# Decoder trunk on one core: low parts moved out of the memory attention and the norm, bias rows made inside the last experts, the attention difference on GpSimd

### What is the reference?

```python
def diff_attention(q, k, v, lq1, lk1, lq2, lk2, subln_g, rel_bias, lambda_init):
    ...
    lam = exp(sum(lq1 * lk1)) - exp(sum(lq2 * lk2)) + lambda_init
    for blk in range(S // Q_BLOCK):
        ...
        s = jnp.einsum('nbhqd,nbhkd->nbhqk', qb, kb).astype(f32) * scale
        bias = rel_bias[t5_bucket(q_pos, k_pos)].astype(f32).transpose(2, 0, 1)
        s = jnp.where(k_pos[None, :] <= q_pos[:, None], s + bias, -jnp.inf)
        p = jax.nn.softmax(s, axis=-1)
        o = jnp.einsum('bhqk,bhkd->bhqd', p[0] - lam * p[1], vh[:, :, :end].astype(f32))
    ...
    o = rmsnorm(o, subln_g) * (1.0 - lambda_init)

def reference(...):
    for i in range(DEPTH):
        hn = rmsnorm(h, norm_mix_g[i])
        ...
        mo = memory_attention(q_mem, kv[:, :, 0], kv[:, :, 1])
        h = h + jnp.concatenate([tok, mo], axis=-1) @ w_out[i]
        h = h + hier_moe(rmsnorm(h, norm_ffn_g[i]), w_group[i], w_router[i], w_exp1[i], w_exp3[i], w_exp2[i])
    return rmsnorm(h, final_norm_g)
```

### What does the change do?

- First layer: of the four low parts of the joined rows (`cat`), only the first stays on GpSimd within the memory attention; VectorE makes the other three behind it, in both layers. The high part of the output unit 2 moves from ahead of the memory attention into it, its low part behind it; in the second layer the low part of output unit 2 moves behind the memory attention too.
- The relative-bias rows (six products, their evictions and writes) and the sums for lambda move from behind the experts into the last six experts of the first layer. The last expert's down product goes to other PSUM banks (0 and 1) than the one before it.
- The low parts of all three ring units of the next layer are made by GpSimd right behind the experts, ahead of the norm; before, two came behind the norm's rows.
- In the attention GpSimd takes the difference of the two weightings (a ratio, a scaling and a sum) and the multiplication of the sub-norm; VectorE keeps scores, maximum (negated in the same instruction), reciprocal and squares. The score buffers become four, the sub-norm's input two, and turning and values come one step later.

```diff
+BIAS_STEP = NE - 6
...
-        mx, nmx, rsum, rec, ratio = sm(2, 2), sm(2, 2), sm(2, 2), sm(4, 2), sm(1)
+        mx, nmx, rsum, rec, ratio = sm(2, 2), sm(2, 2), sm(4, 2), sm(4, 2), sm(2)
...
+                          hflat[:, 768:768 + D])]
...
-        Osb = hflat[:, 3072:3840].rearrange("p (h d) -> p h d", h=HEADS)
+        Osb = [place.rearrange("p (h d) -> p h d", h=HEADS) for place in (hflat[:, 3072:3840], expw[:, 1, 0:768])]
+        Osq = expw[:, 1, 1024:1792].rearrange("p (h d) -> p h d", h=HEADS)
...
-            def low_cat(L, j):
-                pair = slice(2 * j, 2 * j + 2)
-                pool.wait_ge(cat_high, j + 1 + CAT_PAIRS * L)
+            def low_cat(L):
+                pair = slice(0, 2)
+                pool.wait_ge(cat_high, 1 + CAT_PAIRS * L)
                 pool.tensor_tensor(cat_lo[:, pair, :], cat[:, pair, :], cat_hi[:, pair, :].bitcast(F32),
-                                  ALU.subtract).then_inc(cat_lows, 1)
+                                  ALU.subtract).then_inc(cat_low0, 1)
...
-            for n in range(OUTA + 1, INB):
-                low(n)
-                if n == OUTA + 2:
-                    for j in range(CAT_PAIRS):
-                        low_cat(0, j)
+            low(OUTA + 1)
+            low_cat(0)
+            pool.wait_ge(m_oev, MS)
+            low(OUTA + 2)
+            low(OUTA + 3)
             up_low_part(0, 0)
             powers(2)
             expert_rows(0)
-            low(INB)
+            for n in range(INB, INB + RING):
+                low(n)
             overflow_rows(0)
             powers(3)
-            low(INB + 1)
-            low(INB + 2)
 
             pool.wait_ge(b_in, 16)
             pool.affine_select(out=bias, in_=bias, compare_op=ALU.is_ge, fill=NEG, base=P,
                                pattern=[[0, HEADS], [-1, NEAR]], channel_multiplier=1).then_inc(b_mask, 1)
             for n in range(INB + RING, OUTB + 1):
                 low(n)
-            for b in range(NT):
+            def subnorm(b):
                 pool.wait_ge(d_ms, b + 1)
+                if b >= 1:
+                    pool.wait_ge(d_ot, 2 * b)
                 pool.tensor_tensor(orstd, ossq, mhalf[:, 0:HEADS], ALU.pow).then_inc(d_rs, 1)
-                if b in (1, 2):
-                    low(OUTB + b)
-            for j in range(CAT_PAIRS):
-                low_cat(1, j)
+                pool.wait_ge(d_rs, b + 1)
+                pool.tensor_tensor(On, Osb[b % 2], orstd.unsqueeze(2).to_broadcast([P, HEADS, P]), ALU.mult).then_inc(d_on, 1)
+
+            def weights(i):
+                b, hd = STEPS[i]
+                nk, e = (b + 1) * P, E[i % 4]
+                pool.wait_ge(d_rec, i + 1)
+                pool.tensor_tensor(ratio[:, 0:1], rec[:, i % 4, 1:2], rsum[:, i % 4, 0:1], ALU.mult).then_inc(d_ratio, 1)
+                pool.wait_ge(d_ratio, i + 1)
+                pool.tensor_scalar(e[:, 1, 0:nk], e[:, 1, 0:nk], ratio[:, 0:1], neglam, ALU.mult, ALU.mult).then_inc(d_scaled, 1)
+                pool.wait_ge(d_scaled, i + 1)
+                pool.tensor_tensor(e[:, 0, 0:nk], e[:, 0, 0:nk], e[:, 1, 0:nk], ALU.add).then_inc(d_p, 1)
+
+            for i in range(len(STEPS)):
+                weights(i)
+                if i % HEADS == 3 and i > HEADS:
+                    subnorm(i // HEADS - 1)
+                if i == 3 * HEADS + 2:
+                    low(OUTB + 1)
+            subnorm(NT - 1)
+            low_cat(1)
+            pool.wait_ge(m_oev, 2 * MS)
+            low(OUTB + 2)
             low(OUTB + 3)
...
+            def lambda_exp():
                 act.wait_ge(l_sum, 1)
                 act.activation(lexp, lsum, ACT.Exp).then_inc(l_exp, 1)
 
-                for hd in range(HEADS):
-                    act.wait_ge(b_mm, hd + 1)
-                    act.activation(relrows[:, hd, :], bank(hd % 2)[:, 0:REVLEN], ACT.Copy).then_inc(b_ev, 1)
-                    act.wait_ge(b_ev, hd + 1)
-                    act.dma_start(rel_d[hd, :, :], relrows[:, hd, :]).then_inc(b_out, 16)
+            def relative_bias(hd):
+
+                act.wait_ge(b_mm, hd + 1)
+                act.activation(relrows[:, hd, :], bank(3)[:, 0:REVLEN], ACT.Copy).then_inc(b_ev, 1)
+                act.wait_ge(b_ev, hd + 1)
+                act.dma_start(rel_d[hd, :, :], relrows[:, hd, :]).then_inc(b_out, 16)
...
+                    if i == 2 + done and L == 0:
+                        high(OUTA + 2)
...
-                    if hd == 0 and i > 0:
-                        act.wait_ge(d_on, i // HEADS)
-                    act.activation(Osb[:, hd, :], bank(5)[:, 0:P], ACT.Copy, scale=rec[:, i % 4, 0:1]).then_inc(d_oev, 1)
...
-                for i in range(n + 2):
+                for i in range(n + 3):
...
+                    if 2 <= i <= n + 1:
+                        turned(i - 2)
+                    if i >= 3:
+                        result(i - 3)
+                        if (i - 3) % HEADS == 4 and i - 3 > HEADS:
+                            block_out((i - 3) // HEADS - 1)
...
+                    if L == 0 and e == BIAS_STEP - 1:
+                        lambda_exp()
+                    if L == 0 and e >= BIAS_STEP:
+                        relative_bias(e - BIAS_STEP)
...
-            high(OUTA + 2)
             memory_attention(0)
             high(OUTA + 3)
...
-            relative_bias()
-            overflow(0)
             for n in range(1, RING):
                 high(INB + n)
+            overflow(0)
             norm(3, lambda t: act.wait_ge(c_done, t + 1), lambda t: xs[:, t, :])
...
+            def squares_of(b):
+                O = Osb[b % 2]
                 dve.wait_ge(d_oev, HEADS * (b + 1))
                 if b >= 1:
-                    dve.wait_ge(d_ot, 2 * b)
-                link(dve.tensor_tensor(On, Osb, Osb, ALU.mult))
-                link(dve.tensor_reduce(ossq, On, AXX, ALU.add))
+                    dve.wait_ge(d_on, b)
+                link(dve.tensor_tensor(Osq, O, O, ALU.mult))
+                link(dve.tensor_reduce(ossq, Osq, AXX, ALU.add))
                 dve.tensor_scalar(ossq, ossq, 1.0 / P, EPS, ALU.mult, ALU.add).then_inc(d_ms, 1)
-                dve.wait_ge(d_rs, b + 1)
-                dve.tensor_tensor(On, Osb, orstd.unsqueeze(2).to_broadcast([P, HEADS, P]), ALU.mult).then_inc(d_on, 1)
...
+            def low_cats(L):
+                for j in range(1, CAT_PAIRS):
+                    pair = slice(2 * j, 2 * j + 2)
+                    dve.wait_ge(cat_high, j + 1 + CAT_PAIRS * L)
+                    dve.tensor_tensor(cat_lo[:, pair, :], cat[:, pair, :], cat_hi[:, pair, :].bitcast(F32), ALU.subtract
+                                      ).then_inc(cat_lows, 1)
...
+                    if L == 0 and e == BIAS_STEP - 2:
+                        lambda_sums()
+                    if L == 0 and e == NE - 1:
+                        lambda_values()
...
                     link(last)
-                    link(dve.tensor_reduce(mx[:, s, :], E[i % 3][:, :, 0:nk], AXX, ALU.max))
-                    dve.tensor_scalar(nmx[:, s, :], mx[:, s, :], -1.0, None, ALU.mult).then_inc(d_nmx, 1)
+                    dve.tensor_reduce(nmx[:, s, :], E[i % 4][:, :, 0:nk], AXX, ALU.max, negate=True).then_inc(d_nmx, 1)
...
-                    link(dve.reciprocal(rec[:, i % 4, :], rsum[:, s, :]))
-                    link(dve.scalar_tensor_tensor(ratio, rec[:, i % 4, 1:2], neglam, rsum[:, s, 0:1], ALU.mult, ALU.mult))
-                    dve.scalar_tensor_tensor(e[:, 0, 0:nk], e[:, 1, 0:nk], ratio, e[:, 0, 0:nk],
-                                             ALU.mult, ALU.add).then_inc(d_p, 1)
+                    dve.reciprocal(rec[:, i % 4, :], rsum[:, i % 4, :]).then_inc(d_rec, 1)
 
                 n = len(STEPS)
                 dve.wait_ge(b_mask, 1)
@@ -1410,8 +1446,8 @@
                         scores(i)
                     if i >= 1:
                         weights(i - 1)
-                    if i % HEADS == 2 and i > HEADS:
-                        subnorm(i // HEADS - 1)
+                    if i % HEADS == 3 and i > HEADS:
+                        squares_of(i // HEADS - 1)
...
+                    if j < 2:
+                        pe.wait_ge(cat_low0, 1 + L)
+                    else:
+                        pe.wait_ge(cat_lows, j // 2 + (CAT_PAIRS - 1) * L)
...
+                    down_tile(e % 2, 6 if e < NE - 1 else 0).then_inc(e_down, 1)
...
                     if i == 0:
                         queries()
-                    if i >= 2:
-                        values(i - 2)
-                    if 1 <= i <= n:
-                        turn(i - 1)
-                    if i % HEADS == 4 and i > HEADS:
-                        turn_out(i // HEADS - 1)
+                    if i >= 3:
+                        values(i - 3)
+                    if 2 <= i <= n + 1:
+                        turn(i - 2)
+                    if i % HEADS == 0 and i > HEADS:
+                        turn_out(i // HEADS - 2)
```

(60 more changed lines are left out.)

16 lines of the change are left out of this document (2 added, 14 removed).

### What did one profiled run look like?

One profiled execution on the slowest core, in us unless ns is written; L12 is line 12 of the kernel. 1 busy time (PEld: TensorE's weight loads), 2 busy tenths in 40 slices (PEclk: granted clock), 3 DMA queues, 4 the chain that ended last, 5 costly groups with the idle time before them and its releaser, 6 DMA issues.

```text
span 1011.2 us, 10365 instructions
## 1 busy us (share of the span) xinstructions
PE 837.6 (83%) x3928; PEld 609.9 (60%) x3928; DVE 465.9 (46%) x721; ACT 475.8 (47%) x696; POOL 388.2 (38%) x187
## 2 busy tenths in 40 slices
PE   4899999599659999993499999776799389999970
PEld 3666666277447676761377896544478367676740
DVE  1658567614445554433500005887613545554416
ACT  4445566633235565644313225765622146666621
POOL 2510022514045767543623440022332145767532
PEclk9899999699869999996599999875799779999995
DMA  7331225110738999967125222000010749999826
GB/s 281 112 138 61 89 68 212 50 64 0 264 126 300 344 365 354 374 233 273 31 84 208 84 84 83 1 1 1 1 63 5 298 165 348 346 376 361 318 91 249
DMA packets 35666, 174.57 MB, mean 173 GB/s; under 512 B 8320, under 2 KB 10016, under 8 KB 19360
## 3 DMA queue, kind: packets, MB, share of 16 engines
q1 hardware_dynamic: 23600, 152.10, 40.3%
q0 software_dynamic: 9984, 19.13, 5.4%
q10 hardware_dynamic: 2032, 2.67, 0.8%
HBM read 164.82 MB, written 24.25 MB: 187 GB/s over the span
## 4 chain that ended last, share of the span: by engine, by line
PE 68%; DVE 11%; DMA 7%; ACT 5%; issue 4%; POOL 4%; SPq 0%; DVEq 0%; POOLq 0%; PEldq 0%; ACTq 0%
PE ps L1484 35%; PE ps L1770 18%; PE ps L1682 7%; DMA ring<-in_units 4%; PE ps L1732 3%; POOL ring_low L496 2%; DMA arena<-expert_rows 1%; DVE small L1391 1%; PE ps L1497 1%; DVE expw L1187 1%; ACT ring_high L704 1%; DMA xs_all<-xs_rows,small 1%; PE ps L1636 1%; DVE h L1359 1%; POOL hnT_low L508 1%
## 5 line engine op out<-in xcount | busy, mean ns | idle before, releaser
L496 POOL TENSOR_TENSOR ring_low<-ring,ring_high 128x2048 fp32r<-128x2048 f32 (+1 forms) x22 | 99.3, 4518 | 110.0 <-ACT ring_high L704 109.9
L1484 PE MATMUL ps<-expw,memT 128*128 128x512 f32 (+1 forms) x288 | 122.7, 570 | 3.2 <-ACT arena L936 2.9
L1484 PE MATMUL ps<-expw_low,ring_high 128*96 128x512 f32 (+1 forms) x256 | 105.8, 413 | 10.7 <-issue 8.1
L1484 PE MATMUL ps<-hnT_low,ring_high 128*96 128x512 f32 (+1 forms) x256 | 101.0, 394 | 0.0
L1484 PE MATMUL ps<-expw_low,ring_low 128*96 128x512 f32 (+1 forms) x256 | 100.9, 394 | 0.0
L704 ACT ACTIVATE ring_high<-ring 128x2048 fp32r<-128x2048 f32 (+1 forms) x27 | 48.1, 1784 | 91.6 <-DMA ring<-in_units 90.3
L1770 PE MATMUL ps<-ring_high,arena_low 128*128 128x512 f32 x240 | 81.7, 409 | 2.8 <-DVE arena_low L1289 2.8
L1484 PEld LDWEIGHTS ps<-expw,memT 128*128 128x128 f32 x288 | 52.2, 190 | 51.2 <-issue 50.4
L540 POOL TENSOR_TENSOR expw_low<-expw,arena_low 128x2048 fp32r<-128x2048 f32 x12 | 61.8, 5153 | 37.7 <-ACT arena_low L684 37.7
L1770 PE MATMUL ps<-expw_low,arena_low 128*128 128x512 f32 x176 | 71.6, 407 | 0.0
L1770 PE MATMUL ps<-arena_low 128*128 128x512 f32 x192 | 65.6, 414 | 4.7 <-DVE arena_low L1289 4.7
(11 more groups left out here) (249 smaller groups left out, 1876.5 us busy)
## 6 DMA issues: line engine op xcount, KB each, us to landing
expw<-in_experts SPq DMA_DIRECT2D x76, 1024.0 KB, 9.6
ring<-in_units SPq DMA_DIRECT2D x29, 1024.0 KB, 4.8
ring<-in_experts SPq DMA_DIRECT2D x20, 1024.0 KB, 9.7
arena<-expert_rows SPq DMA_DIRECT2D x16, 512.0 KB, 7.4
xs_rows<-arena SPq DMA_DIRECT2D x8, 512.0 KB, 11.8
h<-in_x SPq DMA_DIRECT2D x4, 512.0 KB, 10.4
expw<-in_units SPq DMA_DIRECT2D x2, 1024.0 KB, 7.8
out<-xs_all SPq DMA_DIRECT2D x4, 512.0 KB, 2.6
```

The source lines that it names most:

```text
L496: pool.tensor_tensor(part(ring_lo, n), part(ring, n), part(ring_hi, n).bitcast(F32), ALU.subtract).then_inc(unit_lo, 1)
L1484: ins = mm(dst, lhsT, rhs, start=(k == 0), stop=(k == len(pairs) - 1))
```

### How long did it take before?

| | us |
|---|---|
| median of three runs | 1009.59 |
| lowest, highest | 1007.98, 1009.69 |
| the profiled execution | 1013.28 |
| its span | 1011.2 |

### What did the forecast say?

The prediction took VectorE to bound the attention and the change to act in four stretches where TensorE is not full; -8, -3, -15 and -3 made -29 us, 28 counted: 981.5 us, range 965 to 996 us.

### Did it help?

Change in run time: -0.95%.

The changed kernel took 1000.34 us (median of five runs, 998.91 to 1002.26) against 1009.69 us before: ratio 0.9905, 95% interval 0.9883 to 0.9928. It is faster, by 9 us and not by 28. The profiled executions have spans of 998.2 and 1011.2 us.

What follows compares the result with a forecast made beforehand.

Steps and rivals of the forecast that it cites:

- VectorE bounds the attention, so taking the difference from it gains 8 us over 24 steps: Attention: VectorE, 3.17 us a step in the first block, falls to about 2.2 without difference and two small operations: -8 us.
- the rival: Attention: GpSimd's three dependent operations need over 4 us a step, bound it and lose 20 us, 1015 us; slower given 0.04.
- the forecast 15: Attention as a whole: -8 for the steps, -6 sub-norms, -3 one stall, 2 given back by a deeper pipeline; sum -15 us.
- 6 us for the sub-norms: Attention: three sub-norms stop VectorE 4.4 us each, GpSimd wait included; half of it leaves: -6 us.
- 3 for one stall less: Attention: one of two stalls by unit parts (4.08 us) goes: -3 us.
- The bias products cost 4 us in the experts: Last six experts: six bias products, about 4 us at the full clock, move where TensorE has no gap: +4 us.
- Experts and norm give 3 us net: Experts and norm: +4 us for the bias products against -7 us behind the experts, so -3 us net.
- 7 us coming back behind the experts: Norm's last two low parts fall from 6.83 to about 3 us and bias writes leave the row loads' way: -7 us.
- The first memory attention gives 8 us: First memory attention: 4 us for the long stall, 1 us for each of three short ones, 1 us for the high part: -8.
- the long stall: First memory attention: VectorE's multiplication by the reciprocals, 4.70 us beside GpSimd's low parts where the next took 0.69; 4 us gained.
- a gain of 1 us: First memory attention: ScalarE's high part moves from in front of the attention into it, taken as 1 us gained.
- The second memory attention gives 3 us, for three short stalls fewer: Second memory attention: three short stalls fewer, -3 us.

### Why was the prediction wrong?

**Main cause of the measured outcome.** The gain of 9 us (ratio 0.9905) comes from the attention part of the change, and in it from all but the difference of the weightings: VectorE no longer waits for GpSimd's power at a sub-norm and no longer multiplies there, a second buffer takes the next block's results, the negated maximum saves an operation, one of the two units' low parts leaves the stretch, and a fourth score buffer lets turning and values come a step later. The attention part alone on the old kernel measured 0.9912 of before. With the difference put back on VectorE and all else kept, the kernel measured 0.9884 and the attention took 70.7 us, against 72.8 with the difference on GpSimd and 79.6 before. How much each of those parts gives of the 8.9 us between 79.6 and 70.7 was not measured one by one, so that the sub-norms carry most of it is read and not shown. In VectorE's timelines of these two kernels, three stops of 4.5 us at the sub-norms became 2.1 us each (7.2 us less), and one stall of 3.05 us beside a low part is gone; against that, two tiny operations beside GpSimd's share of the sub-norm last 1.3 and 1.4 us instead of 0.2.

**"VectorE bounds the attention, so taking the difference from it gains 8 us over 24 steps": this step failed, and it is the largest term of the miss.** With the difference put back on VectorE the attention took 70.7 us, with it on GpSimd 72.8 (71.3 to 72.8 in four kernels with the same attention code): the term of 8 us was worth nothing. That VectorE was the bound was read rightly (68 of 79.6 us busy). But the sum booked only what leaves VectorE. On GpSimd the same work is three operations in a chain, 0.19, 0.77 and 1.27 us at 512 columns where VectorE needed 0.22 and 0.75, and they share GpSimd's in-order queue with the sub-norm (1.35 and 1.47 us) and a unit's low part (4.50 us). Beside a sub-norm GpSimd worked 12 us without a gap. With GpSimd's scaling left out, the attention took 65.8 us, 7.0 less; with the low part moved behind it, 68.7, 4.1 less. The prediction had named GpSimd's three operations as the rival, but only as one that bounds every step at over 4 us, which its own rate does not give: three times 512 columns at 2.2 ns make 3.4 us, and the first of the three works on one column. The chain took 2.4 us at 512 columns and 2.0 at 384, and it held up part of the steps only, because other work stood in the same queue. The attention as a whole gave 6.8 us of the forecast 15; the other terms, 6 us for the sub-norms and 3 for one stall less, fit the 7.2 and 3.05 us read above.

**"The bias products cost 4 us in the experts": the direction was right, the size too small.** The prediction took about 4 us for six products at the full clock; each cost TensorE 0.91 us there, 5.5 in all. With them behind the experts again the experts took 172.0 us instead of 177.8, 5.7 less. From before to after the experts grew by only 4.7 us, probably because the last expert's product no longer waits 1.43 us for ScalarE to empty its banks; that part of the edit was not run alone.

**"Experts and norm give 3 us net": wrong in sign.** The forecast had 7 us coming back behind the experts; 2.1 came (42.3 to 40.2 us). The low parts at the norm's end fell from 6.83 to 2.46 us as forecast. What was not asked is what GpSimd's low parts would meet at their new place: VectorE's first addition of expert rows, which lasted 6.95 us instead of 1.28. With two of the three low parts put back to the old place, the stretch took 39.5 us against 40.2: the move is worth nothing, and what came back, 42.3 to 39.5 us, came with the bias products and their writes gone from there. The Trainium skill, "SBUF — State Buffer", section "Who interferes with whom", says that a VectorE instruction with two SBUF inputs contends with a GpSimd instruction that reads SBUF, and that the order of issue decides which of them blocks. By that rule, the addition had to stop just as the subtraction did, and the trace agrees: 6.95 us instead of 1.28. It ended 1.1 us after the last of GpSimd's three low parts, though by their length of 4.5 us only the second was running when it began.

**"The first memory attention gives 8 us": 2.6 came.** Half of the long stall stayed (2.51 of 4.70 us), since one unit's low part still runs there. Of the three short stalls beside the joined rows' low parts (1.84, 2.06 and 1.84 us where 0.69 is free) one stayed at 1.84, since the first of these low parts stays where it was. ScalarE's high part, 1.94 us in the middle of the steps, was booked as a gain of 1 us; it opened a gap of 2.1 us on TensorE, behind which its granted clock was at the lower of its two levels (0.55 of full speed on average from 200 to 210 us, against 1.00 before). How long the clock stayed low differed from trace to trace. In the changed kernel the first products of the projection still took 0.63 us each and the projection with what follows took 77.0 us; in the kernel with two of the three ring low parts put back behind the norm, which is the same program up to there and has the same gap, they took 0.39 and the stretch 75.0. TensorE's timelines, first of the changed kernel, then of that one:

```profile
207.64 0.63 PE L1719 MATMUL ps<-ring_low,expw_low 128*128 128x512 f32 x1
```
```profile
207.22 0.39 PE L1720 MATMUL ps<-ring_low,expw_low 128*128 128x512 f32 x1
```

Six traced kernels share this part of the program: in four that stretch took 74.8 to 75.1 us, like before, and in two 76.6 and 77.0. So the +1.9 us are not a steady cost of the change. Moving the high part alone was not tried.

**"The second memory attention gives 3 us, for three short stalls fewer": the size came out, mostly by luck.** It gave 3.5 us. But with the attention part alone, where VectorE's multiplications still lasted 1.83, 1.84 and 2.01 us beside the joined rows' low parts, the stretch had already fallen by 2.1 us, from 30.2 to 28.1: the last sub-norm's stop lies in this stretch and shrank as the other three did, which the sum did not book here. The low parts account for the other 1.4 us at most.

The terms as measured, -2.6, +2.6, -6.8 and -3.5, sum to -10.3 us; the forecast's were -8, -3, -15 and -3. The rest of the 13 us between the two profiled spans is the sum of the other stretches (-1.1, +1.9, -1.2 and -2.4), which scatter by as much between traces of the same code; the medians differ by 9.35 us.

### What carries over to other kernels?

Work that moves from a saturated engine to an idle one must be priced on the new engine, at its rate, as a chain, and together with all that already stands in its in-order queue; an engine that was idle 84% of a stretch became the bound for the 12 us round a block's end. A long GpSimd operation with SBUF operands must be placed where VectorE does none of the operations listed below as stretched, or the stall moves and does not go: ask of each new place what runs beside it. Work put into a stage where TensorE has no gap costs its full duration (5.7 us for six products here), so put it behind the stage, where the engine waits for memory. And look at a stretch in several traces of the same code before you give a cause for 2 us in it.

### What did the runs show of the hardware?

- Which VectorE operations stand still beside a GpSimd operation on SBUF. Stretched: a product of two SBUF tensors (2.51 us beside a low part, 0.69 alone), a scaled sum of two SBUF tensors (6.95 for 1.28), a difference of two columns (11.50 for 0.15), and a small tensor-with-constants operation (4.33 for 0.17). Not stretched beside a unit's low part in the kernel before: the scaled sum with one operand in PSUM (0.68 us), the reduction (0.69) and the reciprocal (0.17). Operations on one to six columns were held up like those on a thousand.
- GpSimd can be held up too: GpSimd's scaling of 256 columns took 1.33 us instead of 0.55 when it met VectorE's product of squares (0.99 us).
- GpSimd's rates here: 4.50 us for a difference of 2048 columns, 1.27 for 512, 0.46 for 128, 0.19 for one column, and 1.35 us for a power of six columns.
- TensorE's granted clock over the attention rose from 0.76 to 0.86 when GpSimd's scaling was left out, and to 0.83 when its low part was moved away: with the shorter waits the same products took TensorE less time (46.7 and 50.2 us busy instead of 52.8).
- Behind the same gap of 2.1 us on TensorE, the granted clock from 200 to 210 us was 0.55 in one trace and 0.83 in another of the same code.
